# A depthwise convolution fed by 8 taps of 16 channels instead of 4 taps of 32, two neighbouring frames in the columns

**Profiler page.** One profiled execution on the slowest core, in us unless ns is written; L12 is line 12 of the kernel. 1 busy time (PEld: TensorE's weight loads), 2 busy tenths in 40 slices (PEclk: granted clock), 3 DMA queues, 4 the chain that ended last, 5 costly groups with the idle time before them and its releaser, 6 DMA issues.

```text
span 1761.4 us, 39454 instructions; the slowest of 8 cores (1733.9 to 1761.4 us)
## 1 busy us (share of the span) xinstructions
PE 1507.4 (86%) x13286; PEld 896.1 (51%) x13476; DVE 904.3 (51%) x1808; ACT 902.2 (51%) x1852; POOL 577.5 (33%) x805
## 2 busy tenths in 40 slices
PE   2468899898999888999999766799999989999984
PEld 1234666666677545666777444344444444444431
DVE  1156666554645676666564430326365453636466
ACT  1134555667677445667777531435445343535352
POOL 2056555454444555555544440100101010110101
PEclk9679999999999999999999878999999999999998
DMA  7924422323221211221211233744544544554423
GB/s 135 181 61 75 76 77 67 84 67 97 56 73 38 73 55 55 73 73 38 73 49 50 80 72 71 191 111 135 156 133 141 158 148 132 147 147 135 156 73 146
DMA packets 129638, 174.27 MB, mean 99 GB/s; under 512 B 35106, under 2 KB 94806, under 8 KB 129442
## 3 DMA queue, kind: packets, MB, share of 16 engines
q1 hardware_dynamic: 106834, 132.74, 25.6%
q0 software_dynamic: 22608, 39.01, 11.4%
HBM read 133.77 MB, written 60.01 MB: 110 GB/s over the span
## 4 chain that ended last, share of the span: by engine, by line
PE 51%; DVE 14%; DMA 9%; issue 9%; ACT 6%; POOL 5%; SPq 4%; DVEq 1%; ACTq 0%; POOLq 0%; another core or an unknown queue 0%
PE pS L844 5%; PE pA L832 5%; PE pB L832 5%; PE pO L806 5%; PE pA L706 4%; DMA vo<-T 4%; PE pS L832 4%; PE pB L706 4%; PE pM L875 3%; PE pT L875 3%; PE pS L785 3%; SPq L1492 2%; PE pA L723 2%; DMA gd_scr<-gds 2%; DMA u_scr<-u 2%
## 5 line engine op out<-in xcount | busy, mean ns | idle before, releaser
L949 ACT ACTIVATE PT<-pS 128x512 bf16<-128x512 f32 (+2 forms) x390 | 214.0, 573 | 86.4 <-PE pS L785 85.4
L706 PE MATMUL pA<-w,xnT 128*128 128x512 bf16 x586 | 146.3, 389 | 20.3 <-DMA w<-w_in 15.8
L806 PE MATMUL pO<-VA,PT 128*128 128x130 bf16 x2176 | 146.1, 221 | 17.1 <-DVE T L1153 14.8
L706 PE MATMUL pB<-w,xnT 128*128 128x512 bf16 x588 | 145.4, 388 | 15.0 <-ACT T L931 11.3
L844 PE MATMUL pS<-U,cw 128*32 128x512 bf16 (+3 forms) x2560 | 128.1, 343 | 24.2 <-DMA U<-u_scr 15.8
L806 PEld LDWEIGHTS pO<-VA,PT 128*128 128x128 bf16 x2176 | 133.9, 99 | 24.6 <-issue 21.7
L949 ACT ACTIVATE PT<-pM 128x512 bf16<-128x512 f32 (+1 forms) x194 | 111.5, 575 | 59.4 <-PE pM L785 59.4
L785 PE MATMUL pS<-qT,KT 128*128 128x256 bf16 x726 | 132.2, 275 | 8.7 <-ACT PT L949 8.3
L1195 DVE SCALAR_TENSOR_TENSOR u<-tb,pB 128x512 bf16<-128x512 f32 (+2 forms) x72 | 45.3, 629 | 149.0 <-PE pB L832 123.4
L832 PE MATMUL pA<-XN,w1a 128*128 128x512 bf16 (+2 forms) x423 | 98.5, 379 | 8.9 <-ACT tb L975 4.4
L706 PEld LDWEIGHTS pA<-w,xnT 128*128 128x128 bf16 x640 | 61.8, 100 | 78.6 <-issue 23.8
(11 more groups left out here) (195 smaller groups left out, 3203.9 us busy)
## 6 DMA issues: line engine op xcount, KB each, us to landing
U<-u_scr SPq DMA_DIRECT2D x224, 135.0 KB, 3.0
x_scr<-xg SPq DMA_DIRECT2D x33, 512.0 KB, 2.6
x1n<-x_scr SPq DMA_DIRECT2D x33, 512.0 KB, 4.5
xg<-x SPq DMA_DIRECT2D x32, 512.0 KB, 3.8
xt<-x_scr POOLq DMA_DIRECT2D x32, 512.0 KB, 5.6
y<-xt SPq DMA_DIRECT2D x32, 512.0 KB, 2.7
ko<-T SPq DMA_DIRECT2D x32, 256.0 KB, 4.3
vo<-T SPq DMA_DIRECT2D x32, 256.0 KB, 4.4
```

The costliest lines, as they stand in the source:

```text
L706: mm = pe.matmul(bank[b][:, :], input_of(piece[1])[:, dt, :], w0[:, j, dt, :], start=dt == 0, stop=dt == 7)
L806: mm = pe.matmul(bank[b][0:w, c * 130 : (c + 1) * 130], PT[:, p, k, o : o + w], values[:, key_slot(n, j), x, :], start=q == 0 and k == 0 a ...
L949: act.activation(out=PT[:, p % NPT, k, 0:e], in_=bank[b][:, 0:e], func=AF.Exp, scale=0.125).then_inc(out[b], 1)
```

**Old kernel.**

- time, median of 3 runs: 1759.73 us
- span of the profiled execution, slowest core: 1761.4 us
- TensorE busy over the span: 1507.4 us (86%)
- VectorE, ScalarE, GpSimd busy over the span: 904.3, 902.2, 577.5 us
- TensorE busy between 1100 and 1740 us: 577.29 of 640 us, granted clock 0.97
- VectorE, ScalarE, GpSimd busy in that stretch: 325.38, 293.59, 66.08 us
- DMA engines busy in that stretch: 50%

**Computes.**

```python
def _conv_layer(x, conv_state, norm_g, w_in, w_dw, b_dw, ln_g, ln_b, w_out):
    xn = _rmsnorm(x, norm_g)
    z = jnp.einsum('btd,de->bte', xn, w_in)
    a, b, g = jnp.split(z, [C_WIDTH, 2 * C_WIDTH], axis=-1)      # 3 x 1024
    u = a * jax.nn.sigmoid(b)
    ctx = pad 30 frames in front, or put conv_state (30 frames) in front
    c = lax.conv_general_dilated(ctx, w_dw[:, None, :], window_strides=(1,),
            padding='VALID', feature_group_count=C_WIDTH) + b_dw  # 31 taps, by channel
    c = jax.nn.silu(_layernorm(c, ln_g, ln_b)) * jax.nn.silu(g)
    y = x + jnp.einsum('btc,cd->btd', c, w_out)
    return y, ctx[:, -(CONV_WIDTH - 1):]
```

**Patch.** The scratch copy of u in DRAM is kept with its even and odd frames apart (in a group, columns are ordered even frames first, then odd ones; the tokens of layer 1 are loaded and stored with a stride of two rows). It is loaded as U8: 16 channels in 8 shifts, for two steps at a time. The 32 columns of the weights are 16 channels for two neighbouring frames, so a matmul covers 8 taps and runs over half of the tokens. The rows of the result are then (channel, frame parity), with half the channels in one half of the columns; ScalarE copies them to `yc`, and four DMA transfers per segment put them into channel order in `yb`. The square is made by GpSimd from `yb`. The last 30 rows of u are scaled by GpSimd and stored by channel (UH) in place of the transposes (TRU).

```diff
-    u_d = nc.dram_tensor("u_scr", [3, D, PITCH], BF16)
+    u_d = nc.dram_tensor("u_scr", [3, D, 2, HALF], BF16)
...
-    U4 = sb1("U4", [128, 3, 4, 540], BF16)
+    U8 = sb1("U8", [128, 2, 16, 268], BF16)
+    yc = sb1("yc", [128, 2, 512], BF16)
...
# TensorE, CV
-                at.wait_ge(u4_in[s % 3], 64 * segments_upto(s))
+                at.wait_ge(u8_in[s // 2 % 2], 128 * pair_segments_upto(s // 2))
...
-                    for r in range(8):
-                        for q in range(4):
-                            mm = pe.matmul(bank[b][32 * q : 32 * q + 32, c0 : c0 + w], cw[:, x, q, r, :], U4[:, s % 3, q, first + 4 * r : first + 4 * r + w], start=r == 0, stop=r == 7, tile_position=(0, 32 * q))
-                    first += w + 28
+                    v = w // 2
+                    for half in range(2):
+                        for r in range(4):
+                            for q in range(4):
+                                mm = pe.matmul(bank[b][32 * q : 32 * q + 32, c0 + half * v : c0 + half * v + v], cw[:, x, 4 * half + q, r, :], U8[:, s // 2 % 2, 8 * (x % 2) + 4 * half + q, first + 4 * r : first + 4 * r + v], start=r == 0, stop=r == 3, tile_position=(0, 32 * q))
+                    first += v + 12
# TensorE, ST
-                at.wait_ge(*copied("CV", n, x))
+                at.wait_ge(ysq_ready, step_of(n, x) + 1)
# TensorE, TRU
-                for cc in range(4):
-                    tr = pe.transpose(bank["pM"][0:n_o, cc * 128 : (cc + 1) * 128], uo[:, x * 4 + cc, 0:n_o], idf1[:, :])
-                tr.then_inc(full["pM"], 1)
# ScalarE, CV
-                act.activation(out=yb[:, n % 2, x, 0:Tn], in_=bank["pS1"][:, 0:Tn], func=AF.Identity, bias=cols[:, 2, x : x + 1])
-                act.activation(out=ysq[:, x % 2, 0:Tn], in_=bank["pS1"][:, 0:Tn], func=AF.Square, bias=cols[:, 2, x : x + 1]).then_inc(out["pS1"], 1)
+                for _, _, c0, w in segments(n):
+                    for half in range(2):
+                        r = slice(c0 + half * w // 2, c0 + (half + 1) * w // 2)
+                        op = act.activation(out=yc[:, t % 2, r], in_=bank["pS1"][:, r], func=AF.Identity, bias=cols[:, 2 + 3 * half, x : x + 1])
+                op.then_inc(out["pS1"], 1)
# GpSimd
+            elif kind == "CV":
+                t = step_of(n, x)
+                Tn = tokens_of(n)
+                at.wait_ge(y_in[t % 2], 64 * segments_upto(t, 2))
+                pool.tensor_tensor(ysq[:, step_of(n, x) % 3, 0:Tn], yb[:, n % 2, x, 0:Tn], yb[:, n % 2, x, 0:Tn], ALU.mult).then_inc(ysq_ready, 1)
# SyncE, PG
-                at.wait_ge(u_kept[s % 3], 16 * segments_upto(s))
-                if s >= 3:
-                    at.wait_ge(*complete(*piece_before("CV", n, x, 3)))
+                if x % 2 == 0:
+                    continue
+                at.wait_ge(u_kept[(s - 1) % 3], 16 * segments_upto(s - 1, 3))
+                at.wait_ge(u_kept[s % 3], 16 * segments_upto(s, 3))
+                if s >= 5:
+                    at.wait_ge(*complete(*piece_before("CV", n, x, 4)))
                 first = 0
                 for q, t0, _, w in segments(n):
-                    for j in range(4):
+                    v = w // 2 + 12
+                    for a in range(8):
                         sp.dma_start(
-                            out=U4[32 * j : 32 * j + 32, s % 3, :, first : first + w + 28],
-                            in_=bass.AP(u_d, (q * D + x * 128) * PITCH + t0 + 1 + j, [[PITCH, 32], [32 * PITCH, 4], [1, w + 28]]),
-                        ).then_inc(u4_in[s % 3], 16)
-                    first += w + 28
+                            out=U8[16 * a : 16 * a + 16, s // 2 % 2, :, first : first + v],
+                            in_=bass.AP(u_d, (q * D + (x - 1) * 128) * PITCH + a % 2 * HALF + t0 // 2 + 1 + a // 2, [[PITCH, 16], [16 * PITCH, 16], [1, v]]),
+                        ).then_inc(u8_in[s // 2 % 2], 16)
+                    first += v
# SyncE, the copy back
+            elif kind == "CV":
+                t = step_of(n, x)
+                if n >= 2:
+                    at.wait_ge(*complete("TL", n - 2, (len(tiles_of(n - 2)) - 1, 1)))
+                at.wait_ge(*copied("CV", n, x))
+                for _, _, c0, w in segments(n):
+                    v = w // 2
+                    for half in range(2):
+                        for b in range(2):
+                            sp.dma_start(out=yb[64 * half : 64 * half + 64, n % 2, x, c0 + b * v : c0 + b * v + v], in_=yc[b:128:2, t % 2, c0 + half * v : c0 + half * v + v]).then_inc(y_in[t % 2], 16)
```

More of the change, by code:

```diff
@@ L29 @@
 PITCH = SEQ + 32
+HALF = PITCH // 2
 class Seen:
@@ L94 @@
 NG = len(GROUPS)
+TILE_AT = [(g, i) for g in range(NG) for i in range(len(GROUPS[g]))]
 ENDS = [0, 4, NG - 1]
@@ L122, in segments, with segments_upto, pair_segments_upto, x1_slot @@
     return [(t // NTILE, t % NTILE * 128, 0, tokens_of(g))]
-def segments_upto(s):
-    return sum(len(segments(k // 8)) for k in range(s % 3, s + 1, 3))
+def segments_upto(s, period):
+    return sum(len(segments(k // 8)) for k in range(s % period, s + 1, period))
+def pair_segments_upto(p):
+    return sum(len(segments(k // 4)) for k in range(p % 2, p + 1, 2))
+def x1_slot(n):
+    return NT - 1 if n == SAMPLE else prompt_tile(n)
+def token_rows(g, i):
+    first = offset_of(g, i)
+    n = tiles_of(g)[i]
+    c0, w = next((c0, w) for _, _, c0, w in segments(g) if c0 <= first < c0 + w)
+    base = 0 if n == SAMPLE else 128 * prompt_tile(n) - (first - c0)
+    out, p = [], 0
+    while p < width_of(n):
+        b, m = divmod(first - c0 + p, w // 2)
+        size = min(width_of(n) - p, w // 2 - m)
+        out.append((p, size, base + 2 * m + b))
+        p += size
+    return out
+def row_loads(k, period):
+    return sum(len(token_rows(*TILE_AT[j])) for j in range(k % period, k + 1, period))
 def ends_sequence(g):
@@ L291, in work_order @@
             tail(tails)
-        if c == 3 and g > 0 and ends_sequence(g - 1):
-            out.extend([("TRU", g - 1, 0), ("TRU", g - 1, 1)])
+        if c == 7 and ends_sequence(g):
+            out.append(("UH", g, 0))
     e, p = NG - 1, NG - 2
-    out.extend([("P2C", p, 7), ("P2B", p, 6), ("CV", e, 5), ("ST", e, 4), ("P2B", p, 7), ("CV", e, 6), ("ST", e, 5), ("XT", p, 1), ("XT", p, 2), ("CV", e, 7), ("ST", e, 6)])
+    out.extend([("P2C", p, 7), ("P2B", p, 6), ("CV", e, 5), ("ST", e, 4), ("P2B", p, 7), ("XT", p, 1), ("XT", p, 2)])
     tails = [("TL", p, (i, j)) for i in range(len(tiles_of(p))) for j in range(2)]
     tail(tails)
-    out.extend([("ST", e, 7), ("P2S", e, 0), ("XT", p, 3)])
+    out.extend([("CV", e, 6), ("CV", e, 7), ("ST", e, 5)])
+    tail(tails)
+    out.extend([("ST", e, 6), ("XT", p, 3)])
+    tail(tails)
+    out.extend([("ST", e, 7), ("P2S", e, 0)])
     tail(tails)
@@ L441, in build_program @@
     win1_d = din("w_in1", [3, 8, 128, 1024])
-    wdw_d = din("w_dw", [128, 256])
-    cols_d = din("channel_rows", [128, 5, 8])
+    wdw_d = din("w_dw", [128, 512])
+    cols_d = din("channel_rows", [128, 6, 8])
     wout1_d = din("w_out1", [2, 4, 128, 1024])
@@ L457, in build_program @@
     vo_d = dout("vo", [2, SEQ, 512])
-    c1p_d = dout("c1p", [2, 30, D])
+    c1p_d = dout("c1p", [2, 128, 8, 2, 15])
     kso_d = dout("kso", [512, NSAMPLE])
@@ L501, in build_program @@
     idb = sb("idb", [128, 128], BF16)
-    cols = sb("cols", [128, 5, 8], F32)
+    cols = sb("cols", [128, 6, 8], F32)
     nhalf = sb("nhalf", [128, 8], F32)
@@ L518, in build_program @@
     BT = sb0("BT", [128, 4, 2, 128], BF16)
-    BTS = sb0("BTS", [128, 4, 2, NSAMPLE], BF16)
+    sample_bias = ExitStack()
+    BTS = sample_bias.enter_context(nc.sbuf_tensor("BTS", [128, 4, 2, NSAMPLE], BF16))
+    sample_bias.close()
+    blk = sb0("blk", [128, 2, 32], F32)[:, 0, :]
     wmT = sb0("wmT", [128, 4, 128], BF16)
@@ L561, in build_program @@
     yb = sb1("yb", [128, 2, 8, 512], BF16)
-    ysq = sb1("ysq", [128, 2, 512], BF16)
+    ysq = sb1("ysq", [128, 3, 512], BF16)
     mr = sb1("mr", [128, 3, 512], F32)
@@ L606, in build_program @@
     k_kept, v_kept, gv_kept, c1_kept, c1s_kept = (sem(n) for n in ("k_kept", "v_kept", "gv_kept", "c1_kept", "c1s_kept"))
-    idb_ready, ones_ready, half_ready, eps_ready, va_ones, vs_ones = (sem(n) for n in ("idb_ready", "ones_ready", "half_ready", "eps_ready", "va_ones", "vs_ones"))
-    q_zero = sem("q_zero")
+    idb_ready, ones_ready, constants_set, vs_ones = (sem(n) for n in ("idb_ready", "ones_ready", "constants_set", "vs_ones"))
     bias_prep, bias_ready = sem("bias_prep"), sem("bias_ready")
@@ L624, in build_program @@
     u_kept = [sem("u_kept%d" % j) for j in range(3)]
-    u4_in = [sem("u4_in%d" % j) for j in range(3)]
-    uo_ready = sem("uo_ready")
+    u8_in = [sem("u8_in%d" % j) for j in range(2)]
+    yc_ready, ysq_ready = sem("yc_ready"), sem("ysq_ready")
+    y_in = [sem("y_in%d" % j) for j in range(2)]
+    uo_ready, uh_ready = sem("uo_ready"), sem("uh_ready")
```

(75 more changed lines are left out.)

81 lines of the change are left out of this document (37 added, 44 removed).

**Estimate beforehand.** TensorE was taken as the limit in the second layer, busy 577 of 640 us. Terms 57 + 12 - 8 - 10 - 4 gave 47 us faster, rounded for risk to 1716 us, between 1688 and 1770 us.

**Outcome.** New time over old: 1.131, so slower.

The kernel became slower: 1989.23 us (median of 4 runs, 1982.52 to 1996.45) against 1761.03 us (median of 4), a ratio of 1.131 with a 95% interval of 1.128 to 1.134. The predicted 1716 us and its range of 1688 to 1770 us were far off.

The account below looks back on a forecast made before the run.

Parts of the forecast that it names:

- the sums come a step (9 us) later, so mostly this is covered: Layer 1 steps: the copy back's issues and landing are mostly hidden, because its sums come a step, 9 us, later.
- a landing of 2.35 us: Copy back in each step: its transfers land in about 2.35 us before GpSimd squares and the sums may start.
- steps where SyncE arrives late: Layer 1 steps where SyncE is late with the copy back, four issues of about 0.43 us a step: 8 us lost.
- 0.92 us off each full step: Convolution on TensorE: 32 matmuls of 256 columns for 32 of 512 take half of the old 1.84 us.
- for 56 full steps that is 52 us: Convolution in layer 1: 52 us saved over 56 full steps; eight steps of 384 columns add some 5, together 57 us.
- The 12 us for the transposes: Transposes of the last rows go: 12 us saved of 20.3 us of TensorE waits, part being VectorE backlog that stays.
- Group 0, the first and small one: Group 0, bound by SyncE and transfers: eight more issues of 0.43 us a step cost some 10 us net.
- The end, where the sums follow at once: End of the kernel, where the sums follow at once: 4 us lost.
- The strongest way to the other side: Doubled half-size packets fill queues; every copy back late, 1.5 us in 64 steps, 96 us; slower by over 2%: 0.18.

**Why the prediction was wrong.**

The main cause of the 228 us is that TensorE waits for the copy back of the convolution's result (the transfers that put it into channel order) before it can take the sums for the layer norm, and that its clock falls after these waits. With the sums and squares taken from the tile before the copy back, and all transfers still made, the kernel took 1785.6 us, 1.016 times the kernel before; with the change as it is it took 1989.2 us, 1.131 times. So 0.115 of 0.131 is this wait, the lost clock included. The rest is about what the transfers of the copy back cost as load and as issues: without them the kernel took 1755.8 us, 0.9985 times the kernel before.

The step that failed is "the sums come a step (9 us) later, so mostly this is covered", said of the copy back. The prediction priced one part of the path, a landing of 2.35 us, and gave 8 us in all to steps where SyncE arrives late. The path has five parts in a row, and in the step that the timeline shows they measured: ScalarE's copy 0.8 us; SyncE still at the eight loads of U8 (the shifted copies of u for two steps), 3.3 us; the first three of the four issues, 1.8 us; from the issue of the fourth to its landing, 6.7 us; the square, 1.0 us. Together with 0.8 us of short gaps that is 14.4 us from the end of the convolution to the sum, against some 8.4 us of other work. The difference of 6 us, or one like it, comes back in about every second step: 40 waits with 213.9 us between 1100 and 1960 us. When the sums of seven of eight steps were moved a further step back, with nothing else changed, the waits fell to 58.4 us and the time to 1868.7 us.

The landing was the most wrongly sized part: 2.35 us was read from a store of u behind eight small loads, of 39 and 11 KB. The copy back of a full group is issued right behind eight loads of 134 KB, and landed in 6.7 us; that is also the median of its 28 landings on the chain of waits between 1200 and 1900 us, while over all copies back, those of the steps without loads too, the median is 4.7 us (1200 to 1800 us). Neither its queue nor the number of packets alone makes this: with the copy back issued by ScalarE the kernel took 1929.9 us, and with the loads in half the packets 1964.6 us. How the 6.7 us divide between waiting behind the loads and the transfers' own time was not separated.

The clock was no term of the sum at all. Between 1200 and 1600 us the granted clock was 0.98 before, 0.86 after, and 0.97 with the sums taken from the tile before the copy back. The engine's two levels are 2.4 and 1.2 GHz; after a wait of 6 us it ran at the lower one: 8 matmuls of 384 columns took 2.56 us, and 1.30 us before it, at the upper. The Trainium skill, "TensorE: Matmul & The Clock Gate", section "Part 1: The HAM clock gate (the "warmup" mystery)", says that a hardware monitor passes only part of the clock pulses while the engine has been little busy; the trace agrees. The busy time of TensorE rose from 1507 to 1548 us though its work had become less.

The convolution itself was sized well: predicted 0.92 us off each full step, measured 0.85 (1.84 to 0.99 us). But the step "for 56 full steps that is 52 us" failed as well, which took it that all of this shows in the time. Without the copy back the whole kernel gained nothing that can be measured (0.9985, 0.9964 to 1.0005). In its profile the time from the first full convolution to the last is 570.9 us, 17.5 less than the 588.4 of the kernel before, and 8.6 us of that lie at one place where the transposes are gone; against it stand 5.9 us lost in group 0. That leaves some 13 us between the two profiled executions (1761.4 and 1748.5 us), of which the medians show under 1. The starts of the convolutions in one group show where the rest stays. Before: 8.0, 8.0, 10.1, 11.0, 11.0, 12.7, 8.0, 10.6 us (from 1516.86 us). Without the copy back: 7.8, 8.4, 11.6, 10.2, 10.2, 11.9, 7.2, 10.7 us (from 1502.01 us). Four steps of eight keep the 0.85 us; in the others TensorE has the time and waits, for VectorE or for U8 (1.2 us for U8 in the second interval, 1.9 and 1.0 us for VectorE in the third). So an engine that is busy 90% still had other limits right behind it in half of its steps. Without the copy back these are waits of TensorE, 1100 to 1960 us:

```profile
PE pS L888 <- DMA U<-u_scr: 27.0, 11, 6.2
PE pM L911 <- DVE yb L1262: 21.6, 8, 15.6
PE pA L874 <- ACT tb L1011: 10.9, 7, 3.4
PE pA L874 <- DVE XN L1221: 8.4, 4, 3.8
```

The 12 us for the transposes came only in part. Before the change TensorE waited 20.3 us at them for VectorE, in three pieces. The one of 4.6 us went: the two convolutions around it start 15.6 us apart before and 7.0 us without the copy back. The longest, 9.2 us near the end of the kernel, did not: with the transposes gone TensorE waits 15.6 us for VectorE there, at the output projection, with the copy back and without it. A wait for a backlog can move to the next one who needs that engine when the one who waited is taken out.

Group 0, the first and small one, was put at 10 us and cost 41.6 us. Without the copy back it cost 5.9 us (first full convolution at 1117.34 us for 1111.45), with it but with the sums off it 31.3 us (1142.79 us). The copy back's eight more issues a step were rightly seen as the load; most took 0.58 us and not 0.43, and the waits for the square came on top. The end, where the sums follow at once, was put at 4 us and cost some 12: the last group's fifth convolution to its last, start to start, took 10.3 us before and 22.7 us after, with the longest wait for the square, 11.9 us, between them. Behind the last convolution nothing was lost (61.6 and 60.4 us).

The strongest way to the other side (about 1812 us) was named, but for the wrong reason: it had queues so full that every copy back is late. At 66% busy they were not full, as the 91% in the run with the sums off the copy back shows. It was a latency in a fixed order of work, and with 1989 us it cost far more.

**What to carry to other kernels.**

When a result goes through a transfer before the next engine uses it, add up the whole way in a step that has other transfers in it: the copy, the issuer's other work, the issues, the landing behind them, and the operation after it. Compare that with the work that stands between in the consumer's own order, and give the consumer one more step of distance when it is near. A saving on the busiest engine is worth only as much as the steps in which nothing else is close behind; and a wait for a backlog is not simply won by taking out the instruction that waits.

**What the runs showed of the hardware.**

Half the packets for the same bytes save far less than half of the engines' time. In the two kernels without the copy back, between 1200 and 1600 us, the hardware queue moved 48.0 MB in 63371 packets with 72.2% of the 16 engines (73 ns a packet, worked out), and 47.9 MB in 45771 packets with 63.6% (89 ns a packet): 28% fewer packets, 12% less time. Nor is the number all that changed: the kernel before moved 46.9 MB in 35181 packets with 42.0%, 76 ns each at 1334 bytes on average. Why the engines are so much busier with U8 than they were with U4 was not tested.

GpSimd's square slows VectorE. In the run without the copy back the timeline has both side by side:

```profile
1504.56 0.68 DVE L1253 TENSOR_TENSOR t<-yb,mr 128x512 f32<-128x512 bf16 x1
...
1508.04 1.29 POOL L1442 TENSOR_TENSOR ysq<-yb 128x512 bf16<-128x512 bf16 x1 [0.47 <-ACT yb L1029]
1508.35 1.53 DVE L1253 TENSOR_TENSOR t<-yb,mr 128x512 f32<-128x512 bf16 x1
```

The same operation takes 0.68 us alone and 1.53 us when it begins beside a square. The groups of instructions of that run show which are hit (count, busy us, mean ns, idle before):

```profile
L1256 DVE TENSOR_TENSOR t<-t,mr 128x512 f32<-128x512 f32 x56 | 47.4, 847 | 5.8
...
L1262 DVE TENSOR_TENSOR yb<-t,SG 128x512 bf16<-128x512 f32 x56 | 41.3, 750 | 0.0
L1236 DVE SCALAR_TENSOR_TENSOR u<-tb,pB 128x512 bf16<-128x512 f32 x54 | 37.0, 685 | 102.3 <-PE pB L874 77.7 <-ACT tb L1011 24.7
```

The means of the first two were 692 and 685 ns in the kernel before; the third, which reads PSUM, had 687 and stays at 685. The Trainium skill, "SBUF — State Buffer", section "SBUF: two separate sides", says that VectorE, in an operation with two inputs in SBUF, and GpSimd, in one that reads SBUF, take turns on one pair of ports, the later one waiting for the whole instruction of the other. The trace agrees: the 1.53 us end about 0.55 us after the square does. On the three norm operations this is some 16 us of VectorE's time (56 times 155, 68 and 65 ns), in the very steps where TensorE waits for it. Whether it takes the gain there was not tested.
